# Moving the pieces of a conditioning-vector computation to other steps of the second layer's output projection and feed-forward

## Chip, cores and metric

One core of one Trainium2 chip runs the whole program in one launch. The metric is the device time of one execution in microseconds (us).

## What is computed

The reference is a transformer of three layers on 512 "latent" tokens and 256 "context" tokens, all of width 1024, in float32. Layer 0 is one block, layers 1 and 2 are the two layers of a second block. Each layer is modulated by six vectors of width 1024 that are made from a conditioning vector. Cut to what matters here, for layer 1:

```python
m_lat = split(silu(c) @ ada_w[l] + ada_b[l], 6)       # for the 512 latent tokens
m_ctx = split(silu(c_ctx) @ ada_w[l] + ada_b[l], 6)   # for the 256 context tokens
y = even_mixer(modulate(x, m[0], m[1]), ...)          # two kinds of attention, then @ w_out
x = layer_norm(ALPHA * x + m[2] * y, ln_g[l, 0], ln_b[l, 0])
u = modulate(x, m[3], m[4]) @ w_up                    # 1024 -> 2 x 2816
u = conv_b + sum(shift(u, j) * conv_w[j] for j in range(3))
a, g = split(u, 2)
x = layer_norm(ALPHA * x + m[5] * ((silu(g) * a) @ w_down), ln_g[l, 1], ln_b[l, 1])
```

## The kernel before

Each engine has a program of its own, written out in the order in which it runs: `tensor_program` (TensorE), `vector_program` (VectorE), `scalar_program` (ScalarE), `gpsimd_program` (GpSimd) and `sync_program` (the DMA queue of SyncE, here SP). They meet in semaphores. An instruction that waits holds back everything behind it on its engine or queue.

**Products.** Matrix products with the weights are made as three products of a high and a low part: ScalarE copies a weight block from the staging buffer STG to its high part WH (L1999), VectorE subtracts to get the low part WL (L1769), each in two halves. STG, WH and WL hold two blocks each, used in turn.

**Conditioning.** `ada(first, last)` makes the modulation vectors. Its list ADA has 17 blocks; block 10 is vector 5 of layer 1 (the gate of the feed-forward result), blocks 11 to 15 belong to layer 2. A block is eight *cells* of 128 rows of the weight. For each cell a 512 KB piece of the weight is loaded into one of two halves of ADAW, and VectorE multiplies it by a column of the condition and adds it to ACC (L1363 for cell 0, L1366 for the others), once for the latent vector and, in blocks 10, 11 and 12, once more for the context vector. Blocks 13 to 15 have one vector. Then TensorE sums ACC over the partitions (L642 for a gate, L649 otherwise), and VectorE adds the result to the bias (L1377 for a gate). `ada` is a generator of ten steps a block: eight cells, an empty one and the finish; on TensorE nine empty ones and the matmuls. `step(bg, n)` takes the next n steps at that place of the engine's program. On SP the same list is a generator of loads: eight loads and two empty steps a block, where the load of a cell waits until VectorE has used the cell two before it (L536). Block 10 alone is loaded by GpSimd (`row_blocks`, L2445), under the same rule.

**Layer 1's output projection** (`w_out`) runs over six token tiles, latent tiles 2 to 5 and then context tiles 0 and 1. TensorE makes two halves of 24 matmuls a tile. VectorE multiplies by the gate (L1738), adds the old x (L1744), and does the layer norm of the tile before (L1671 to L1683, with ScalarE in between). GpSimd adds the norm's bias (L2509) and makes low parts (L2530).

**Layer 1's feed-forward** (`ffn`) runs over the 34 *items* of `PLAN[1]`: 22 "up" items (one of 22 pairs of 128 columns of `w_up`) and 12 "down" items, in the order up 0, 1; down 2, 3; up 4 to 7; down 8, 9; up 10 to 13; down 14, 15; up 16 to 19; down 20, 21; up 22 to 25; down 26, 27; up 28 to 31; down 32, 33. An up item is 48 matmuls of 512 columns for the latent tokens and 48 of 256 for the context tokens. ScalarE (L2299), VectorE (L1858, L1861), ScalarE (L2307), GpSimd (L2608), ScalarE (L1999, AH) and VectorE (L1866, AL) turn each result into the input of the down items. On VectorE and ScalarE item p starts with the split of item p+1's weights. At the end of an item VectorE, TensorE and SP each take steps of `ada`. SP's part, which the lines of the diff do not touch, is this:

```python
def ffn(L, bg):
    ...
    fetch(0)
    for pi in range(len(PLAN[L])):
        if pi + 1 < len(PLAN[L]):
            fetch(pi + 1)
        step(bg, 0 if L == 1 and pi < 2 else 2)
    step(bg, 100)
```

`fetch(p)` (L525) loads item p's 1 MB of weights into STG once the split of item p-2 is done. SP starts with block 11 here, and its first two loads wait for cells 6 and 7 of block 10.

Of the kernel before, what the change touches and what calls it, by code (L numbers as in the profile page):

```python
# [504 lines left out]
    return 2 if p == 0 else 1 if p <= 10 else 0  # L505


def has_turn(L, u):
    return UNITS[L][u][2] not in ("v", "vb")

# [106 lines left out]
def tensor_program(k, e, w):  # L617
# [302 lines left out]
    def w_out(L, bg):  # L920
        for x in (k.dv_end, k.ac_end, k.pl_end):
            w.wait_ge(*x(("att", L)))
        for i, n in out_order(L):
            tt = WOUT_TT[L][i]
            xh, xl = k.out_parts(L, i)
            b = take(("wo", L, tt, n))
            for c in range(8):
                wh, wl = k.out_weights(L, n, c // 4)
                x = slice(c * P, (c + 1) * P)
                w.wait_ge(*k.ac_xh((L, tt, c // 4)))  # L930
                w.wait_ge(*k.dv_wolo((L, n, c // 4, c % 4 // 2)))
                e.matmul(PS[:, b, :], xh[:, x], wh[:, c % 4, :], start=c == 0, stop=False)
                e.matmul(PS[:, b, :], xh[:, x], wl[:, c % 4, :], start=False, stop=False)
                w.wait_ge(*(k.pl_xl if L == 1 else k.dv_xl)((L, tt, c // 4)))
                m = e.matmul(PS[:, b, :], xl[:, x], wh[:, c % 4, :], start=False, stop=c == 7)  # L935
            m.then_inc(*k.pe_wout.up((L, tt) if n else (L, tt, 0)))
            freed[b] = [k.dv_yg(("wo", L, tt, n))]
            if n:
                step(bg, 3 if L == 0 else (3, 1, 1, 1, 0, 0)[i])

    def ffn(L, bg):
        F, plan, chunks, groups = k.ff[L], PLAN[L], CHUNKS[L], GROUPS[L]
        HH, HL = k.halves(L)
        for gi, (vec, tts) in enumerate(groups):
            for c in range(8):
                b = take(("fx", L, gi, c))
                for i, tt in enumerate(tts):
                    w.wait_ge(*k.mid_ready(L, tt))
                    m = e.transpose(PS[:, b, i * P:(i + 1) * P], k.x(tt)[:, c * P:(c + 1) * P], ident)
                m.then_inc(*k.pe_xt.up(("f", L, gi, c)))  # L950
                freed[b] = [k.dv_y(("fx", L, gi, c)) if c % 2 else k.ac_y(("fx", L, gi, c))]

        def up(pi, gi, wh, wl):
            T = len(groups[gi][1]) * P

            def three(b, j, c, first, last):
                h_, l_ = wh[:, c, j * P:(j + 1) * P], wl[:, c, j * P:(j + 1) * P]
                e.matmul(PS[:, b, 0:T], h_, HH[gi][:, c, :], start=first, stop=False)  # L958
                e.matmul(PS[:, b, 0:T], h_, HL[gi][:, c, :], start=False, stop=False)  # L959
                return e.matmul(PS[:, b, 0:T], l_, HH[gi][:, c, :], start=False, stop=last)  # L960

            if pi == 0:
                bs = [take(("up", L, pi, gi, j)) for j in range(2)]
                for c in range(8):
                    w.wait_ge(*k.dv_lo(("fx", L, gi, c)))
                    w.wait_ge(*k.dv_wlo((L, pi, c // 4)))
                    for j in range(2):
                        m = three(bs[j], j, c, c == 0, c == 7)
                        if c == 7:
                            m.then_inc(*k.pe_up.up((L, pi, gi, j)))  # L970
            else:
                bs = []
                for j in range(2):
                    bs.append(take(("up", L, pi, gi, j)))
                    for c in range(8):
                        w.wait_ge(*k.dv_wlo((L, pi, c // 4)))
                        m = three(bs[j], j, c, c == 0, c == 7)
                    m.then_inc(*k.pe_up.up((L, pi, gi, j)))
            if L == 0:
                freed[bs[0]], freed[bs[1]] = [k.ac_y((L, pi, gi))], [k.dv_y((L, pi, gi))]  # L980
            else:
                freed[bs[0]], freed[bs[1]] = [k.dv_y((L, pi, gi, 0))], [k.dv_y((L, pi, gi, 1))]

        def down(pi, gi, tt, b, c, n, us):
            wh, wl = k.split(L, pi)
            w.wait_ge(*k.dv_lo((L, max(p for p in ups if p < pi), gi)))
            AH, AL = k.acts(L, us)[gi]
            s = slice((tt - groups[gi][1][0]) * P, (tt - groups[gi][1][0] + 1) * P)
            for i in range(n):
                ah, al = AH[:, c + i, s], AL[:, c + i, s]  # L990
                first, last = c + i == 0, c + i == len(us) - 1
                w.wait_ge(*k.dv_wlo((L, pi, int(i >= n // 2))))
                e.matmul(PS[:, b, :], ah, wh[:, i, :], start=first, stop=False)  # L993
                e.matmul(PS[:, b, :], ah, wl[:, i, :], start=False, stop=False)  # L994
                m = e.matmul(PS[:, b, :], al, wh[:, i, :], start=False, stop=last)  # L995
            return m

        ups = [pi for pi, q in enumerate(plan) if q[0] == "up"]
        for pi, q in enumerate(plan):
            us = chunks[q[1]]  # L1000
            if q[0] == "up":
                wh, wl = k.split(L, pi)
                for gi in range(len(groups)):
                    up(pi, gi, wh, wl)
                step(bg, 2)
                continue
            _, g, h, c0, n = q
            c = c0 - us[0]
            if g < len(chunks) - 1:
                if c == 0:  # L1010
                    bs = {tt: take(("down", L, g, h, tt)) for _, tts in groups for tt in tts}
                for gi, (vec, tts) in enumerate(groups):
                    for tt in tts:
                        m = down(pi, gi, tt, bs[tt], c, n, us)
                        if c + n == len(us):
                            m.then_inc(*k.pe_down.up((L, g, h, tt)))
                            freed[bs[tt]] = [k.dv_yg((L, g, h, tt))]
                        elif (gi, tt) == (len(groups) - 1, tts[-1]):
                            m.then_inc(*k.pe_down.up((L, pi)))
            elif h == 1:  # L1020
                for gi, (vec, tts) in enumerate(groups):
                    for tt in tts:
                        for hh in range(2):
                            b = take(("down", L, g, hh, tt))
                            m = down(pi - 1 + hh, gi, tt, b, 0, n, us)
                            m.then_inc(*k.pe_down.up((L, g, hh, tt)))
                            freed[b] = [k.dv_yg((L, g, hh, tt))]
            step(bg, 2)
        step(bg, 100)

    bg = ada(0, 1)
# [316 lines left out]
def vector_program(k, e, w):  # L1348
# [354 lines left out]
    def w_out(L, bg):  # L1703
# [21 lines left out]
        for h in range(2):  # L1725
            for i in range(2):
                out_weights_low(L, 1, h, i)
        step(bg, 2 if L else 4)
        for i, tt in enumerate(WOUT_TT[L]):
            for n in range(2):  # L1730
                gi, slot = 0 if tt >= 2 else 2, (2 * i + n) % 4
# [16 lines left out]
            if late is not None:  # L1748
                after(late)
            late = tt  # L1750
            step(bg, 2 if L == 0 else int(i < 4))
        after(late)

    def ffn(L, bg):
# [81 lines left out]
        for pi, q in enumerate(plan):  # L1836
# [30 lines left out]
            else:  # L1867
# [6 lines left out]
                elif h == 1:  # L1874
# [5 lines left out]
                            residual(g, 1, tt)  # L1880
                            late = tt
                    after(late)
            step(bg, 2)
        step(bg, 100)

    for tt in ALL:
# [539 lines left out]
def gpsimd_program(k, e, w):  # L2426
# [84 lines left out]
    def w_out(L, blocks):  # L2511
# [10 lines left out]
        if L:  # L2522
# [10 lines left out]
            if L == 1:  # L2533
                low(0)
                low(1)
            step(blocks, 2)
            for i in range(len(tts)):
                if L == 1 and i + 2 < len(tts):
                    low(i + 2)
                if i:  # L2540
                    layer_norm("a", L, tts[i - 1])
                step(blocks, int(i < 4))
            return

        def spill(tt):
# [14 lines left out]
            step(blocks, 2)  # L2560
        spill(LAT[-1])

    def ffn(L):
        F, plan, chunks, groups = k.ff[L], PLAN[L], CHUNKS[L], GROUPS[L]
        ups, at = ups_of(L), {x: i for i, x in enumerate(residuals(L))}
        n_ys = 4
# [34 lines left out]
        for pi, q in enumerate(plan):  # L2601
            if q[0] == "up":
                for gi, (vec, tts) in enumerate(groups if L else ()):
                    T, i = len(tts) * P, ups.index(pi)
                    y = [F["TMP"][:, tmp_place(L, i, gi, j) * 512:tmp_place(L, i, gi, j) * 512 + T] for j in range(2)]
                    w.wait_ge(*k.ac_gate((L, pi, gi)))
                    w.wait_ge(*k.dv_y((L, pi, gi, 0)))
                    e.tensor_tensor(y[1], y[1], y[0], ALU.mult).then_inc(*k.pl_gate.up((L, pi, gi)))  # L2608
                if L == 1 and pi == ups[-1]:
                    w.wait_ge(*k.pe_up((1, pi, 1, 1)))  # L2610
                    gains("f", 1)
# [38 lines left out]
    e.drain().then_inc(*k.pl_end.up(("att", 0)))  # L2650
    w_out(0, blocks)
    e.drain().then_inc(*k.pl_end.up(("wo", 0)))
    ffn(0)
    e.drain().then_inc(*k.pl_end.up(("ff", 0)))

    for L in (1, 2):
# [15 lines left out]
        e.drain().then_inc(*k.pl_end.up(("att", L)))  # L2672
        w_out(L, blocks)
        e.drain().then_inc(*k.pl_end.up(("wo", L)))
        ffn(L)
        e.drain().then_inc(*k.pl_end.up(("ff", L)))
    for s in k.out_st:
        w.wait_ge(*s())
# [129 lines left out]
```

## Time and profile before

| | |
|---|---|
| time, three runs | 2691.16, 2692.49, 2693.51 us (median 2692.49) |
| profiled execution | 2691.16 us, its span 2689.2 us |
| TensorE matmuls busy | 2426.3 us, 90% of the span |
| VectorE busy | 1643.1 us, 61% |
| ScalarE busy | 973.2 us, 36% |
| GpSimd busy | 383.2 us, 14% |
| layer 1's output projection | about 1276 to 1375 us of the span |
| layer 1's feed-forward | about 1387 to 1960 us |

All times inside the program are counted from the start of the span. In the rows PE is TensorE, DVE VectorE, ACT ScalarE, POOL GpSimd, and SPq SyncE's queue; L12 is line 12 of the kernel. Matmuls are pipelined, so the spacing of their starts counts, not their length.

### The profile page before, as it was taken

What the parts mean: (1) busy time and instruction counts of PE and PEld (TensorE: products, weight loads), DVE (VectorE), ACT (ScalarE), POOL (GpSimd) and SP (SyncE); (2) the same over time, 40 slices, a digit from 0 to 9 for tenths busy, and PEclk for the clock granted to TensorE, in tenths of its full rate; (3) what the DMA queues carried; (4) which work ended last, traced back from release to release, by engine and by line L of the source; (5) the groups of instructions that cost most, each with busy time, mean ns of one, the idle gap of its engine ahead of it and who ended that gap; (6) DMA issues with size and microseconds to landing.
All of it is one profiled execution on the core that took longest, in us unless ns stands there. A gap on an engine that the chain in (4) does not pass through costs nothing.

```text
span 2689.2 us, 33501 instructions
## 1 busy us (share of the span) xinstructions
PE 2426.3 (90%) x13322; PEld 1964.8 (73%) x13322; DVE 1643.1 (61%) x2754; ACT 973.2 (36%) x1766; POOL 383.2 (14%) x363
## 2 busy tenths in 40 slices
PE   5998899999989899988969999999968998999995
PEld 5875567778877777655758888888857776878774
DVE  3538586565675642887778665654464976645355
ACT  1425453422212421766242232332332763424232
POOL 0010102100021000000410213212231001101122
PEclk9999999999999899999979999999979998999997
DMA  6212014643543221100313323322212111422221
GB/s 235 67 62 92 16 57 172 241 147 136 173 141 126 95 77 62 34 29 15 134 32 123 113 92 128 127 81 91 79 47 71 33 66 60 157 94 89 76 86 47
DMA packets 79067, 255.47 MB, mean 95 GB/s; under 512 B 5697, under 2 KB 10433, under 8 KB 70465
## 3 DMA queue, kind: packets, MB, share of 16 engines
q1 hardware_dynamic: 65088, 203.44, 22.1%
q0 software_dynamic: 12528, 45.62, 4.9%
q10 hardware_dynamic: 1296, 4.28, 0.4%
q8 instruction: 106, 1.74, 0.3%
q14 instruction: 49, 0.39, 0.0%
HBM read 243.88 MB, written 9.44 MB: 94 GB/s over the span
## 4 chain that ended last, share of the span: by engine, by line
PE 69%; DVE 12%; ACT 6%; issue 5%; POOL 2%; DMA 0%; DVEq 0%; POOLq 0%; ACTq 0%
PE PS L958 10%; PE PS L960 10%; PE PS L959 10%; PE PS L993 5%; PE PS L994 5%; PE PS L995 5%; PE PS L826 3%; PE PS L729 3%; PE PS L726 3%; PE PS L727 3%; PE PS L839 2%; PE PS L868 2%; ACT HT L2138 2%; DVE SM L1568 1%; PE PS L935 1%
## 5 line engine op out<-in xcount | busy, mean ns | idle before, releaser
L958 PE MATMUL PS<-HH,WH 128*128 128x512 f32 x1056 | 417.3, 395 | 6.3 <-DVE WL L1769 4.7
L959 PE MATMUL PS<-HL,WH 128*128 128x512 f32 x1056 | 414.4, 392 | 0.0
L960 PE MATMUL PS<-HH,WL 128*128 128x512 f32 x1056 | 414.0, 392 | 0.0
L1999 ACT ACTIVATE WH<-STG 128x1024 fp32r<-128x1024 f32 (+1 forms) x204 | 198.9, 1022 | 330.7 <-PE PS L995 256.2
L993 PE MATMUL PS<-WH,AH 128*128 128x512 f32 x616 | 247.9, 402 | 37.8 <-DVE AL L1866 24.2
L1769 DVE TENSOR_TENSOR WL<-STG,WH 128x1024 fp32r<-128x1024 f32 (+1 forms) x204 | 239.3, 1214 | 63.5 <-ACT WH L1999 63.0
L1366 DVE SCALAR_TENSOR_TENSOR ACC<-ADAW,CS,ACC 128x1024 f32<-128x1024 f32 x182 | 245.4, 1386 | 17.4 <-DMA ADAW<-in_w_ada 14.9
L994 PE MATMUL PS<-WL,AH 128*128 128x512 f32 x616 | 245.3, 398 | 0.0
L995 PE MATMUL PS<-WH,AL 128*128 128x512 f32 x616 | 244.6, 397 | 0.0
L958 PEld LDWEIGHTS PS<-HH,WH 128*128 128x128 f32 x1056 | 200.7, 190 | 48.9 <-issue 5.8
L959 PEld LDWEIGHTS PS<-HL,WH 128*128 128x128 f32 x1056 | 200.7, 190 | 41.9 <-issue 0.7
L960 PEld LDWEIGHTS PS<-HH,WL 128*128 128x128 f32 x1056 | 200.2, 190 | 42.3
L2591 POOL TENSOR_TENSOR X<-X,LOW 128x512 f32<-128x512 f32 x110 | 154.3, 1417 | 481.1 <-DVE LOW L1783 481.0
L726 PE MATMUL PS<-PW,HTH 128*128 128x512 f32 (+3 forms) x528 | 201.7, 382 | 21.5 <-ACT HTH L1999 12.1
L2138 ACT ACTIVATE HT<-PS,SM 128x768 f32<-128x768 f32 (+3 forms) x224 | 177.6, 793 | 77.9 <-DVE SM L1568 67.1
L729 PE MATMUL PS<-PW,HTL 128*128 128x512 f32 (+3 forms) x528 | 200.5, 380 | 3.1 <-DVE HTL L1403 3.0
L727 PE MATMUL PS<-PW,HTH 128*128 128x512 f32 (+3 forms) x528 | 198.5, 376 | 0.0
L993 PEld LDWEIGHTS PS<-WH,AH 128*128 128x128 f32 x616 | 119.1, 193 | 67.5 <-issue 42.9
L2299 ACT ACTIVATE TMP<-PS,COLS 128x512 f32<-128x512 f32 (+1 forms) x132 | 91.8, 701 | 205.3 <-PE PS L960 205.0
L2608 POOL TENSOR_TENSOR TMP<-TMP 128x512 f32<-128x512 f32 x66 | 72.6, 1100 | 649.4 <-ACT TMP L2307 649.4
L826 PE MATMUL PS<-REG 64*128 64x256 f32 (+2 forms) x768 | 131.8, 463 | 33.4 <-ACT HT L2138 12.4
L1866 DVE TENSOR_TENSOR AL<-TMP,AH 128x512 fp32r<-128x512 f32 x88 | 55.0, 625 | 173.5 <-ACT AH L1999 173.5
(205 smaller groups left out, 4399.6 us busy)
## 6 DMA issues: line engine op xcount, KB each, us to landing
STG<-in_w_up SPq DMA_DIRECT2D x66, 1024.0 KB, 6.8
ADAW<-in_w_ada SPq DMA_DIRECT2D x104, 512.0 KB, 4.0
STG<-in_w_down SPq DMA_DIRECT2D x20, 1024.0 KB, 5.1
ADAW<-in_w_ada POOLq DMA_DIRECT2D x32, 512.0 KB, 4.2
STG<-in_w_ffn_out SPq DMA_DIRECT2D x10, 1024.0 KB, 6.8
STG<-in_ev_w_in SPq DMA_DIRECT2D x8, 1024.0 KB, 5.1
spill<-X POOLq DMA_DIRECT2D x14, 512.0 KB, 5.0
STG<-in_w_in SPq DMA_DIRECT2D x6, 1024.0 KB, 5.5
```

The costliest lines, as they stand in the source:

```text
L726: e.matmul(PS[:, b, 0:n], hh[:, c, s], wh[:, i, :], start=c == 0, stop=False)
L727: e.matmul(PS[:, b, 0:n], hh[:, c, s], wl[:, i, :], start=False, stop=False)
L729: m = e.matmul(PS[:, b, 0:n], hl[:, c, s], wh[:, i, :], start=False, stop=c == 7)
L958: e.matmul(PS[:, b, 0:T], h_, HH[gi][:, c, :], start=first, stop=False)
L959: e.matmul(PS[:, b, 0:T], h_, HL[gi][:, c, :], start=False, stop=False)
L960: return e.matmul(PS[:, b, 0:T], l_, HH[gi][:, c, :], start=False, stop=last)
L993: e.matmul(PS[:, b, :], ah, wh[:, i, :], start=first, stop=False)
L994: e.matmul(PS[:, b, :], ah, wl[:, i, :], start=False, stop=False)
L995: m = e.matmul(PS[:, b, :], al, wh[:, i, :], start=False, stop=last)
L1366: e.scalar_tensor_tensor(out=a, in0=raw, scalar=k.CS[:, col:col + 1], in1=a, op0=ALU.mult, op1=ALU.add).then_inc(*k.dv_ada.up((i, c, v)))
L1769: e.tensor_tensor(lo[:, x], raw[:, x], hi[:, x].bitcast(F32), ALU.subtract).then_inc(*k.dv_wlo.up((L, pi, i)))
L2138: e.activation(k.att[L]["HT"][:, at * 768:at * 768 + nk], k.scores(name, n)[:, 0:nk], ACT.Exp, bias=k.small("att", n), scale=sign, accum_o ...
```

## The change

The steps of blocks 10 to 15 are taken at other places, on VectorE, TensorE and GpSimd. In layer 1's output projection VectorE took two cells ahead of the tiles and one after each of the first four; now it takes none ahead and one after each of the first five. In layer 1's feed-forward the three engines' numbers of steps after items 0, 1 and 2 were 2, 2 and 2 on VectorE and TensorE; now they are 2, 3 and 0. GpSimd loads the last cell of block 10 in the feed-forward. Layers 0 and 2 keep their steps, and `sync_program` is as before.

```diff
+def ffn_steps(L, pi):
+
+    return (2, 3, 0)[pi] if L == 1 and pi < 3 else 2
...
@@ tensor_program, w_out
-                step(bg, 3 if L == 0 else (3, 1, 1, 1, 0, 0)[i])
+                step(bg, 3 if L == 0 else int(i < 5))
...
@@ tensor_program, ffn (after an up item, and after a down item)
-                step(bg, 2)
+                step(bg, ffn_steps(L, pi))
...
-            step(bg, 2)
+            step(bg, ffn_steps(L, pi))
...
@@ vector_program, w_out
-        step(bg, 2 if L else 4)
+        if L == 0:
+            step(bg, 4)
         for i, tt in enumerate(WOUT_TT[L]):
...
-            step(bg, 2 if L == 0 else int(i < 4))
+            step(bg, 2 if L == 0 else int(i < 5))
...
@@ vector_program, ffn
-            step(bg, 2)
+            step(bg, ffn_steps(L, pi))
...
@@ gpsimd_program, w_out
-            step(blocks, 2)
             for i in range(len(tts)):
...
-                step(blocks, int(i < 4))
+                step(blocks, int(i < 5))
...
@@ gpsimd_program, ffn
-    def ffn(L):
+    def ffn(L, blocks):
...
                     e.tensor_tensor(y[1], y[1], y[0], ALU.mult).then_inc(*k.pl_gate.up((L, pi, gi)))
+                step(blocks)
```

## Rows read from the trace of the kernel before

**Rows 1.** Windows, feed-forward of layer 1 (busy time and count of PE, PEld, DVE, ACT, POOL; clock; DMA).
```profile
1387.00:1958.00 571.00, 564.28 (x2980) 486.45 (x2979) 341.61 (x461) 172.20 (x256) 123.22 (x102) 0.98 0.29 99
```

**Rows 2.** Who waited for whom, TensorE, 1425 to 1958 us (total, times, longest).
```profile
PE PS L993 <- DVE WL L1769: 2.8, 1, 2.8
PE PS L993 <- DVE G L1377: 2.6, 1, 2.6
```

**Rows 3.** VectorE in time, output projection (start, length, instruction, idle before).
```profile
1289.81 1.40 DVE L1363 TENSOR_SCALAR ACC<-ADAW,CS 128x1024 f32<-128x1024 f32 x2
...
1300.86 0.69 DVE L1738 TENSOR_TENSOR REG<-PS,G 128x512 f32<-128x512 f32 x1 [7.25 <-PE PS L935]
...
1305.07 2.47 DVE L1366 SCALAR_TENSOR_TENSOR ACC<-ADAW,CS,ACC 128x1024 f32<-128x1024 f32 x2
...
1347.04 4.62 DVE L1366 SCALAR_TENSOR_TENSOR ACC<-ADAW,CS,ACC 128x1024 f32<-128x1024 f32 x2
...
1359.80 2.34 DVE L1744 SCALAR_TENSOR_TENSOR X<-REG 128x512 f32<-128x512 f32 x1
```

**Rows 4.** TensorE in time: item 1's two halves, gate, item 2; end of item 6.
```profile
1403.70 0.40 PE L958 MATMUL PS<-HH,WH 128*128 128x512 f32 x1
...
1414.60 0.28 PE L958 MATMUL PS<-HHc,WH 128*128 128x256 f32 x1
...
1420.36 3.60 PE L642 MATMUL PS<-ACC,CON 128*128 128x512 f32 x8
1426.51 0.76 PE L993 MATMUL PS<-WH,AH 128*128 128x512 f32 x1 [2.55 <-DVE G L1377]
...
1495.78 2.19 PE L649 MATMUL PS<-CON,ACC 128*128 128x1 f32 x18
```

**Rows 5.** VectorE in time: ends of items 1 to 3, item 4, two later ends.
```profile
1424.87 2.47 DVE L1377 TENSOR_TENSOR G<-G,PS 128x512 f32<-128x512 f32 x4
...
1441.44 2.35 DVE L1769 TENSOR_TENSOR WL<-STG,WH 128x1024 fp32r<-128x1024 f32 x2
...
1451.67 4.87 DVE L1366 SCALAR_TENSOR_TENSOR ACC<-ADAW,CS,ACC 128x1024 f32<-128x1024 f32 x4
...
1458.72 0.74 DVE L1858 SCALAR_TENSOR_TENSOR TMP<-PS,COLS,TMP 128x511 f32<-128x511 f32 x1
...
1464.43 0.69 DVE L1866 TENSOR_TENSOR AL<-TMP,AH 128x512 fp32r<-128x512 f32 x1 [2.73 <-ACT AH L1999]
...
1469.03 4.86 DVE L1366 SCALAR_TENSOR_TENSOR ACC<-ADAW,CS,ACC 128x1024 f32<-128x1024 f32 x4
...
1550.13 5.90 DVE L1366 SCALAR_TENSOR_TENSOR ACC<-ADAW,CS,ACC 128x1024 f32<-128x1024 f32 x4
...
1710.08 2.67 DVE L1366 SCALAR_TENSOR_TENSOR ACC<-ADAW,CS,ACC 128x1024 f32<-128x1024 f32 x2
```

**Rows 6.** SP's queue in time: loads of two cells, then of item 5's weights.
```profile
1439.15 2.72 SPq L536 DMA_DIRECT2D ADAW<-in_w_ada  x2
1441.92 0.43 SPq L525 DMA_DIRECT2D STG<-in_w_up  x1
```

**Rows 7.** Loads issued 1438 to 1444 us, then one at 1611 us (KB, us to landing).
```profile
ADAW<-in_w_ada SPq DMA_DIRECT2D x2, 512.0 KB, 3.9
STG<-in_w_up SPq DMA_DIRECT2D x1, 1024.0 KB, 6.7
...
STG<-in_w_down SPq DMA_DIRECT2D x1, 1024.0 KB, 7.8
```

**Rows 8.** ScalarE in time: start of item 4, the split of item 5's weights.
```profile
1448.66 2.01 ACT L1999 ACTIVATE WH<-STG 128x1024 fp32r<-128x1024 f32 x2 [10.27 <-DMA STG<-in_w_up]
```

**Rows 9.** TensorE in time after a wait, layer 2's feed-forward.
```profile
2365.05 0.77 PE L993 MATMUL PS<-WH,AH 128*128 128x512 f32 x1 [6.02 <-DVE AL L1866]
...
2368.17 0.40 PE L994 MATMUL PS<-WL,AH 128*128 128x512 f32 x1
```

**Rows 10.** Windows, right after that wait (the clock is the third number from the end).
```profile
2365.00:2367.00 2.00, 1.95 (x5) 1.60 (x6) 1.95 (x2) 0.96 (x2) 0.00 (x0) 0.50 0.00 0
```

More of the change, by code:

```diff
@@ L2652, in gpsimd_program @@
     e.drain().then_inc(*k.pl_end.up(("wo", 0)))
-    ffn(0)
+    ffn(0, iter(()))
     e.drain().then_inc(*k.pl_end.up(("ff", 0)))
@@ L2674, in gpsimd_program @@
         e.drain().then_inc(*k.pl_end.up(("wo", L)))
-        ffn(L)
+        ffn(L, blocks)
         e.drain().then_inc(*k.pl_end.up(("ff", L)))
```

## Prediction, made before the changed kernel ran

> **What bounds the kernel now.** I read the page for the shares, then the windows over layer 1, then the waits of TensorE there, and last the instructions of each engine in order of time, because the change only moves work. In the feed-forward TensorE's matmuls are busy 564 of 571 us [rows 1], and from item 2 on it waits hardly at all, 2.6 and 2.8 us being its longest waits [rows 2]. The reader should see that this stage is bound by TensorE as long as weights arrive in time. In the output projection it is another matter: VectorE is idle for 7.25 us before the first tile's gate and then works through to the end of the stage with only short waits inside a layer norm [rows 3], so there each instruction of VectorE after 1300.86 us counts, and none before.
>
> Lengths I use. An up item takes 10.9 us for the latent half (1403.70 to 1414.60) and 5.8 us for the context half, 16.7 together [rows 4]; the 512-column matmul thus goes at 0.227 us, which makes a down item of four column blocks (72 of them) 16.3 us and items 2 and 3 (36) 8.2 us each.
>
> **Output projection.** Ahead of the tiles two cells go; they lay in front of the 7.25 us idle [rows 3], so that gains nothing. After tile 0 VectorE now does cell 0 (1.40 for both vectors) where it did cell 2 (2.47): 1.1 us less [rows 3]. After the fifth tile it gets a cell it did not have. There the norm's bias addition of GpSimd runs at the same time, as it does after tile 3, where the two instructions take 4.62 us in place of 2.47; the addition of x that now suffers beside GpSimd (2.34 where an undisturbed one is 0.69, by the shorter neighbours) is then freed of it [rows 3]. So 4.6 less 1.65, 3.0 us more. Net **+1.9 us**, on the path: item 0 waits for what VectorE does after its last norm. Bounds: 1.4 (cell undisturbed, 2.47 less 1.07) and 3.5 (nothing freed).
> A sentence of the Trainium skill bears on this (GPSIMD Engine Reference, Specifications): GpSimd's access to SBUF is shared with VectorE and contends with VectorE instructions that have two SBUF inputs. The trace agrees with 4.62 against 2.47 us for the same two instructions [rows 3]; were it otherwise the net would be 1.4.
>
> **The gate of item 2.** Block 10's cells 6 and 7 were done after item 0, now 5 and 6 are, and cell 7 after item 1. TensorE takes the gate's matmuls (3.60 us) at the end of item 1 and before item 2, and they need cell 7. Before, they started at once at 1420.36, then TensorE waited 2.55 us for the gate's first two additions, which VectorE began at 1424.87 when it had done item 1's tail, and item 2 began at 1426.51 [rows 4, 5]. Now VectorE does cell 7 first (2.5 us from 1424.87), the first matmuls can start at 1426.2 after the latent half of it, and the last ends 3.6 us later, at 1429.8. Item 2 then starts at about 1430.1: **+3.6 us**. Lower bound 2.5 (the cell alone), upper 5.5 (the matmuls at half clock for their first part).
>
> **What SP does, the large term.** SP's program is not changed: from item 2 on it issues two loads of cells after each weight load, and the load of cell c+2 waits until VectorE has used cell c. VectorE now uses each cell of blocks 11 to 15 one item later. The queue is in order, so the weight load behind those cell loads is late too. Before, cells 0 and 1 of block 11 were done at the end of item 2, at 1441.4, and item 5's weights were issued at 1441.92 [rows 5, 6]: two items ahead of use. Now these cells are done at the end of item 3, and the split of item 5's weights stands at the start of item 4, on ScalarE and VectorE, with item 4's results behind it. The row of ScalarE shows that it does stop there for a load (10.27 us, for the same item 5), then under cover of item 3 [rows 8]. Three loads of every block meet this: those for items 5, 6, 7; 10, 11, 12; 15, 16, 17; 20, 21, 22; 25, 26, 27. The other two in five are issued with an item to spare, since SP's two empty steps come then.
>
> Let E(p) be VectorE's end of item p, cells included. A late load is issued 0.5 us after E(p) (1441.44 to 1441.92), lands 6.7 us later with two-vector blocks and 7.8 with one-vector blocks, where the cell load is closer ahead of it [rows 5 to 7]; half a split is 1.0 on ScalarE and 1.2 on VectorE [rows 5, 8]. So TensorE may start item p+2 at **E(p)+9.4** (one vector: 10.5). VectorE goes on: second half of the split, then 10.3 us of chain (1458.72 to 1469.03), then cells, 4.8 or 2.6 us [rows 5]; so **E(p+1) = E(p)+25.7** (24.6) if item p+1 is up, against 16.7 on TensorE. If it is down, six gate products of 0.69 replace the chain: E(p)+18.4 for one vector, against 16.3. The first down item after an up item needs the first low part of it, 6.4 us into the chain (1465.1): E(p)+18.1. Without a late load E is 4.5 us (1420.36 to 1424.87) plus cells after TensorE's end of an up item [rows 4, 5]. Counting from TensorE's end of the item named:
>
> Block 11 (from item 3). Without cells in item 2 VectorE ends item 3's products some 3.7 us after TensorE, plus 3.7 of cells: E(3)=7.4. Item 5 may start at 16.8 (wait 0.1), E(4)=33.1, item 6 at 42.5 against 33.5 (9.0), E(5)=58.8, item 7 at 68.2 against 59.2 (9.0), E(6)=84.5. Item 7 ends at 84.9, the block's 32 small matmuls at 0.12 [rows 4] end at 88.8, and item 8's input is ready at 84.5+2.4+6.4=93.3 (4.5). Together 22.6.
> Block 12 (item 8). E(8)=4.4; E(9)=16.3+0.7+5.9=22.9, the cells being slowed by GpSimd [rows 5]; items 10 and 11 are in time. E(10)=48.6, item 12 at 58.0 against 49.7 (8.3); E(11)=74.3, item 13 at 76.5 against 74.7 (1.8). Together 10.1.
> Block 13 (item 13). E=7.1, item 15 at 17.6 against 16.3, item 16 at 36.0 against 33.9, item 17 at 54.4 against 52.7: 5.1.
> Block 14 (item 18). E=7.1, item 20's input at 25.2 against 16.7 (8.5), item 21 0.7, item 22 2.1: 11.3.
> Block 15 (item 23). Item 25 0.9, E(24)=31.7, item 26's input at 49.8 against 34.3 (15.5), item 27 0.7: 17.1.
> The five give **+66.2 us**.
>
> **Clock.** After a wait of 6.02 us TensorE was granted 0.50 of full speed, the 1.2 GHz level [rows 10], and seven matmuls took 3.1 us instead of 1.6 [rows 9]: 1.5 us a wait, hidden where VectorE is what TensorE waits for next. It remains once in blocks 11, 12, 14 and 15: **+6** (bounds 0 and 12).
>
> Sum: 1.9+3.6+66.2+6 = 77.7. On the profiled execution's 2691.2 us (2.0 outside its span; the median of the runs is 1.3 higher) this is **2769 us**.
>
> Bounds of the large term: landing enters some 12 times. A weight load can't land sooner than the 3.9 us of the half-sized ones [rows 7]; 2.8 us less each gives about 34 less, 2735. One us more gives 2781, two 2793.
> The Trainium skill (DMA: Bandwidth & Descriptors, Anatomy of one DMA) fits a DMA issued by GpSimd as about 2.0 us plus bytes at 436 GB/s. For 1 MB that is an estimate of 4.4 us, where the row has 6.7 behind two cell loads [rows 7]. By the page's figure the whole would be about 2741; the trace decides.
>
> **Rivals.**
> *Short landing.* In a wait nothing but two cell loads is under way, and the weights could land nearly as fast as the 512 KB pieces. For: the 3.9 us. Against: the 6.7 us was measured behind just such a pair [rows 6, 7]. About 2738. 7 in 100.
> *The loads stay hidden.* ScalarE's 10.27 us stop cost nothing before [rows 8]; if the stops fit beside items of 16.7 us, only 1.9+3.6 remain: 2697, within 0.2%. Against: 9.4 plus a lag of 7 eats the whole item already, and the lag grows. 8 in 100.
> *Faster.* With no cells in item 2 VectorE, which in items 4 to 6 works with hardly a pause, gains 3.7 us on TensorE, and the late waits of the feed-forward (2.55, 2.8, each with 1.5 of slow clock) [rows 2, 9] might go: 8.4 less against 1.9 more, 2685. It decides only if neither cell 7 nor a load is waited for. 4 in 100.
> *Worse.* Landings near 9 us, or cells slowed by GpSimd throughout: above 2795. 5 in 100.
> The forecast: 76 in 100, within 2750 to 2790.
>
> **Numbers.** 2769; the range 2735 to 2795 takes in the short landing's upper part and leaves the hidden, the faster and the worse case out. A change under 0.2% (5.4 us) is about what can't be told here. Faster 4, same 8, slower 88 in 100.
>
> **What would show it.** After the change: SP's weight load for item 5 issued after the cells of item 3, not of item 2; ScalarE waiting for STG before L1999 some 13 times; TensorE idle before L958 "from DVE WL" twice by about 9 us near items 6 and 7, and before L993 "from DVE AL" by about 8 and 15 us at items 20 and 26; L642 waiting some 6 us for L1366; the feed-forward 70 to 80 us longer, its PEclk lower, the projection 2 us longer; layers 0 and 2 alike. I am wrong if weight loads are issued as early as before, or if ScalarE's waits on them stay off TensorE's path.

## The result, and the profile after the change

| | before | after |
|---|---|---|
| time, median of four runs (range) | 2693.0 us (2691.2 to 2695.6) | 2785.5 us (2784.2 to 2786.7) |
| span of the profiled execution | 2689.2 us | 2791.0 us |
| TensorE matmuls busy | 2426.3 us, 90% | 2458.8 us, 88% |

The changed kernel takes 1.034 times as long (95% interval 1.0325 to 1.0361): 92.5 us more (88 to 97), where the prediction said 77.7 more. The profiled execution of the changed kernel (2793.0 us) lies 7.5 above its own median, and is already 4.8 us late where layer 1's output projection begins, in code that is the same in both. So places are compared below by how much the shift grows from one to the next, and sizes are taken from timed runs where there are any. Most lines of the changed kernel have numbers 5 or 6 higher: L958 is L963, L993 is L998, L642 is L647, L1366 is L1371, L1769 is L1775, L1783 is L1789, L1866 is L1872, L1999 is L2005.

The window over the feed-forward answers to [rows 1]: 93 us longer for almost the same matmuls, the mean clock 0.92 where it was 0.98.

```profile
1389.00:2053.00 664.00, 585.95 (x2966) 499.70 (x2965) 354.91 (x469) 173.85 (x265) 130.33 (x101) 0.92 0.25 86
```

The waits of TensorE from 1425 to 2060 us (total, times, longest) answer to [rows 2], whose two waits, of 2.6 and 2.8 us, were the longest there.

```profile
PE PS L963 <- DVE WL L1775: 29.3, 6, 8.9
PE PS L998 <- DVE AL L1872: 24.7, 3, 15.8
PE PS L998 <- DVE LOW L1789: 9.0, 3, 3.7
PE PS L647 <- DVE ACC L1371: 5.9, 1, 5.9
PE PS L998 <- DVE TMP L1867: 3.6, 1, 3.6
```

The reader should see waits for the low parts of weights (WL), for the input of a down item (AL, and TMP before it), for a free PSUM bank (LOW), and for cell 7 of the gate (ACC). Behind all but the last stands one cause. The waits of ScalarE from 1400 to 2060 us show it:

```profile
ACT WH L2005 <- DMA STG<-in_w_up: 170.9, 10, 28.3
...
ACT WH L2005 <- DMA STG<-in_w_down: 56.9, 5, 11.9
```

Fifteen loads are late, three in each of five blocks; before, ScalarE stopped once, for 10.27 us [rows 8]. SP's queue in time, the loads of cells and the weights of item 5 and item 6, answers to [rows 6]:

```profile
1462.08 2.72 SPq L541 DMA_DIRECT2D ADAW<-in_w_ada  x2
1464.84 0.43 SPq L530 DMA_DIRECT2D STG<-in_w_up  x1
1488.22 2.72 SPq L541 DMA_DIRECT2D ADAW<-in_w_ada  x2
1490.98 0.43 SPq L530 DMA_DIRECT2D STG<-in_w_up  x1
```

ScalarE could start on item 5's weights at 1472.04, 7.2 us after their issue; its row answers to [rows 8].

```profile
1472.04 2.00 ACT L2005 ACTIVATE WH<-STG 128x1024 fp32r<-128x1024 f32 x2 [21.20 <-DMA STG<-in_w_up]
```

VectorE in time shows the rest of the chain that the prediction wrote as E(p): the cells of item 3 end at 1464.4 and release SP, the split of item 5's weights holds VectorE until 1473.13, then come item 4's results and its cells.

```profile
1461.97 2.48 DVE L1371 SCALAR_TENSOR_TENSOR ACC<-ADAW,CS,ACC 128x1024 f32<-128x1024 f32 x2
1473.13 2.36 DVE L1775 TENSOR_TENSOR WL<-STG,WH 128x1024 fp32r<-128x1024 f32 x2 [8.69 <-ACT WH L2005]
...
1485.71 4.87 DVE L1371 SCALAR_TENSOR_TENSOR ACC<-ADAW,CS,ACC 128x1024 f32<-128x1024 f32 x4
```

The end of those cells, 1490.6, releases the second of the next pair of cell loads and with it item 6's weights at 1490.98. That is the loop: each load waits for the end of VectorE's item, and VectorE's next item waits for the load.

Starts of items on TensorE, before and after, say where the 93 us are. The last column takes off the shift that was there at the row above.

| TensorE starts | before | after | shift | added since the row above |
|---|---|---|---|---|
| item 0 | 1385.54 | 1392.75 | 7.2 | 2.4 beyond the 4.8 at the projection's start |
| item 4 | 1444.34 | 1456.79 | 12.5 | 5.2: gate 4.1, slower clock in item 0 1.1 |
| item 8 (block 11) | 1516.58 | 1554.49 | 37.9 | 25.5 |
| item 14 (block 12) | 1621.56 | 1678.82 | 57.3 | 19.4 |
| item 19 (block 13) | 1705.96 | 1769.34 | 63.4 | 6.1 |
| item 23 (block 14) | 1774.25 | 1853.11 | 78.9 | 15.5 |
| item 28 (block 15) | 1859.22 | 1960.13 | 100.9 | 22.0 |

The last five add up to 88.5. From item 28 on the shift stays. Of the 2.4 at item 0, 0.6 lie ahead of the first tile's gate product, where TensorE ran a few more matmuls at the slow clock; from that product to item 0 the stage takes 86.4 us where it took 84.7.

### The profile page after: what moved, and what is told of

It is laid out like the page before. It is cut to its first block, busy times and chain, and to the rows that moved or that the text cites. A ratio compares the mean times of both kernels' runs of the same rounds, so it can differ in the third digit from the quotient of the medians.

```text
span 2791.0 us, 33501 instructions
## 1 busy us (share of the span) xinstructions
PE 2458.8 (88%) x13322; PEld 1985.4 (71%) x13322; DVE 1651.8 (59%) x2754; ACT 970.8 (35%) x1766; POOL 393.8 (14%) x363
## 4 chain that ended last, share of the span: by engine, by line
PE 57%; DVE 17%; issue 7%; ACT 6%; POOL 4%; DMA 3%; SPq 0%; POOLq 0%; DVEq 0%; ACTq 0%
PE PS L963 7%; PE PS L964 7%; PE PS L965 7%; PE PS L998 3%; PE PS L999 3%; PE PS L1000 3%; PE PS L831 3%; PE PS L734 3%; PE PS L731 3%; PE PS L732 3%; DVE ACC L1371 3%; PE PS L844 2%; PE PS L873 2%; DMA STG<-in_w_up 2%; ACT HT L2144 2%
## 5 line engine op out<-in xcount | busy, mean ns | idle before, releaser
L963 PE MATMUL PS<-HH,WH 128*128 128x512 f32 x1056 | 422.8, 400 | 35.6 <-DVE WL L1775 34.0
L2005 ACT ACTIVATE WH<-STG 128x1024 fp32r<-128x1024 f32 (+1 forms) x204 | 198.9, 1023 | 473.3 <-DMA STG<-in_w_up 220.3
L1775 DVE TENSOR_TENSOR WL<-STG,WH 128x1024 fp32r<-128x1024 f32 (+1 forms) x204 | 242.8, 1231 | 201.1 <-ACT WH L2005 200.6
L998 PE MATMUL PS<-WH,AH 128*128 128x512 f32 x616 | 252.9, 411 | 71.4 <-DVE AL L1872 47.7
L1371 DVE SCALAR_TENSOR_TENSOR ACC<-ADAW,CS,ACC 128x1024 f32<-128x1024 f32 x182 | 252.2, 1424 | 17.8 <-DMA ADAW<-in_w_ada 15.3
L963 PEld LDWEIGHTS PS<-HH,WH 128*128 128x128 f32 x1056 | 203.9, 193 | 80.5 <-issue 36.1
L2596 POOL TENSOR_TENSOR X<-X,LOW 128x512 f32<-128x512 f32 x110 | 163.9, 1509 | 519.0 <-DVE LOW L1789 518.8
L731 PE MATMUL PS<-PW,HTH 128*128 128x512 f32 (+3 forms) x528 | 199.7, 378 | 21.7 <-ACT HTH L2005 12.3
L998 PEld LDWEIGHTS PS<-WH,AH 128*128 128x128 f32 x616 | 121.8, 198 | 102.7 <-issue 73.3
L1872 DVE TENSOR_TENSOR AL<-TMP,AH 128x512 fp32r<-128x512 f32 x88 | 55.0, 625 | 173.4 <-ACT AH L2005 173.4
L844 PE MATMUL PS<-CON,HT 128*128 128x128 f32 x832 | 135.6, 288 | 15.9 <-DVE HT L1610 8.3
```

The costliest lines, as they stand in the source:

```text
L731: e.matmul(PS[:, b, 0:n], hh[:, c, s], wh[:, i, :], start=c == 0, stop=False)
L1371: e.scalar_tensor_tensor(out=a, in0=raw, scalar=k.CS[:, col:col + 1], in1=a, op0=ALU.mult, op1=ALU.add).then_inc(*k.dv_ada.up((i, c, v)))
L1775: e.tensor_tensor(lo[:, x], raw[:, x], hi[:, x].bitcast(F32), ALU.subtract).then_inc(*k.dv_wlo.up((L, pi, i)))
```

## The experiments

Each was timed beside the kernel before on the same chip; a difference of times goes against that kernel's median there.

**SP's cell loads one item later.** The changed kernel, with SP's steps moved by the one item by which VectorE's cells were moved:

```diff
-            step(bg, 0 if L == 1 and pi < 2 else 2)
+            step(bg, 0 if L == 1 and pi < 3 else 2)
```

> The changed kernel with one number of SyncE's program changed, so that its loads of cells for blocks 11 to 15 also start one item later (after item 3). Theory A (weight loads queued behind late cell loads): only the projection's 1.9 and the gate's 4 to 5 us stay, so 2697 to 2701, about 86 us below the changed kernel. Theory B (the moved steps themselves delay VectorE and TensorE): the time stays at about 2785.

Measured: 2702.32 us, ratio 1.0029 (1.0019 to 1.0040), 8.8 us above before; just above the expected 2697 to 2701 (the interval of the 8.8 is 5 to 11). This is everything of the change except the late loads, so these cost 92.5 - 8.8 = 83.7 us. The waits of TensorE after 1425 us are back to the gate, the 2.8 us of [rows 2], and nothing else over 1 us within the feed-forward. SP's queue in time shows item 5's weights issued at 1438.59 with no cell load in front:

```profile
1438.59 0.33 SPq L530 DMA_DIRECT2D STG<-in_w_up  x1
1458.10 2.72 SPq L541 DMA_DIRECT2D ADAW<-in_w_ada  x2
1460.86 0.43 SPq L530 DMA_DIRECT2D STG<-in_w_up  x1
```

**The steps of VectorE and TensorE after item 2 put back.** The changed kernel with the other side of the same mismatch undone:

```diff
-    return (2, 3, 0)[pi] if L == 1 and pi < 3 else 2
+    return (2, 3, 2)[pi] if L == 1 and pi < 3 else 2
```

> The changed kernel with two steps of VectorE and TensorE put back after item 2 (2, 3, 2 in place of 2, 3, 0); SyncE as in both kernels. Theory A: cells are used as early as before, weight loads are in time, 2697 to 2701. A theory that freeing item 2 helps VectorE: slower than the run with SyncE's loads moved. Theory B: near 2785.

Measured: 2702.51 us, ratio 1.0030 (1.0019 to 1.0040), the same as the one before it. So neither side is bad by itself; what costs is that the two lists stand one item apart.

**The mismatch alone, in the kernel before.** Nothing of the change, only SP's steps one item earlier:

```diff
-            step(bg, 0 if L == 1 and pi < 2 else 2)
+            step(bg, 0 if L == 1 and pi < 1 else 2)
```

> The kernel before with one number changed: SyncE's loads of cells start after item 1 in place of item 2, VectorE and TensorE as before. Theory A: weight loads for items 4, 5, 6, 9, 10, 11 and so on are now late, 80 to 115 us slower, near 2790. Theory B: no change, 2693.

Measured: 2794.72 us, ratio 1.0370 (1.0354 to 1.0386), 101.2 us more. One number in SP's program gives the whole slowdown, and some more. The waits of TensorE have the same three kinds as in the changed kernel:

```profile
PE PS L993 <- DVE AL L1866: 35.1, 4, 14.7
PE PS L958 <- DVE WL L1769: 29.6, 5, 7.3
PE PS L993 <- DVE LOW L1783: 9.6, 3, 4.2
```

Against the changed kernel AL is 10.4 us longer, while the 3.6 of TMP are gone; all these waits together are 7.7 us longer, which is part of the 17.5 us between 101.2 and the 83.7 of the late loads there. Here the late loads are one item earlier against the order of up and down items; that this is why was not tried.

**The projection's part alone.** The kernel before, with one cell ahead of the tiles and one after each of the first five, in VectorE and GpSimd, so that no step of the feed-forward moves:

```diff
-        step(bg, 2 if L else 4)
+        step(bg, 1 if L else 4)
...
-            step(bg, 2 if L == 0 else int(i < 4))
+            step(bg, 2 if L == 0 else int(i < 5))
```

> The kernel before with only one cell ahead of the projection's tiles and one after each of the first five (1 and 1,1,1,1,1,0); the feed-forward as before. The added cell beside GpSimd's bias addition costs 4.6 less 1.65 of relief: 3.0 us, 2696. Rival: the end of the projection has slack, 2693.

Measured: 2697.92 us, ratio 1.0013 (1.0004 to 1.0022), 4.4 us more, with an interval of 1 to 6. The expected 3.0 lies in it, and the trace has it more closely: from the first tile's gate product to item 0 this kernel takes 87.5 us (1302.71 to 1390.20) where the kernel before takes 84.7 (1300.86 to 1385.54), 2.8 more.

**The gate's part, with one cell less in the projection.** The kernel before, with two cells ahead, one after each of three tiles and three steps after item 1, so that cell 7 comes after item 1 and blocks 11 to 15 stay where they were (GpSimd's loads of block 10 move along):

```diff
-                step(bg, 3 if L == 0 else (3, 1, 1, 1, 0, 0)[i])
+                step(bg, 3 if L == 0 else (3, 1, 1, 0, 0, 0)[i])
...
-            step(bg, 2)
+            step(bg, ffn_steps(L, pi))   # 3 for layer 1's item 1, else 2
...
-            step(bg, 2 if L == 0 else int(i < 4))
+            step(bg, 2 if L == 0 else int(i < 3))
```

> The kernel before with the projection's last cell taken out (2 and 1,1,1,0,0,0) and cell 7 of block 10 after item 1 (steps 2, 3, 2), SyncE untouched. Gate: plus 4 to 5 us as in the changed kernel's trace; projection: one cell beside GpSimd less, minus about 3 us. Together plus 1 to 2 us, 2694 to 2695; in the trace TensorE waits about 6 us before the gate's matmuls. Rival (the gate's wait is hidden by what follows): minus 3, 2690.

Measured: 2696.67 us, ratio 1.0013 (1.0004 to 1.0021), 3.7 us more, with an interval of 1 to 6, in which the expected 1 to 2 lie. The trace shows both parts at about the expected size. From the first tile's gate product to item 0 it takes 81.9 us (1303.28 to 1385.14) for 84.7, so the cell that is gone gives 2.8 back. From item 1 to item 4 it takes 44.3 us (1403.64 to 1447.97) for 40.6, 3.7 more for the gate. Together that is 0.9; the rest of the 3.8 us by which its span is longer lies ahead of the first tile's gate product (2.4) and in slower matmuls of item 0 (0.4), neither of which the edit touches. TensorE in time has the gate as in the changed kernel, eight matmuls behind a wait for ACC:

```profile
1426.33 5.42 PE L647 MATMUL PS<-ACC,CON 128*128 128x512 f32 x8 [5.87 <-DVE ACC L1371]
```

**The other way.** If cells ahead of the tiles are hidden and cells after them are not, more should go ahead. The kernel before, with four ahead and one after each of two tiles, in VectorE and GpSimd:

```diff
-        step(bg, 2 if L else 4)
+        step(bg, 4)
...
-            step(bg, 2 if L == 0 else int(i < 4))
+            step(bg, 2 if L == 0 else int(i < 2))
```

> The kernel before with four cells ahead of the projection's tiles and one after each of the first two (4 and 1,1,0,0,0,0); feed-forward and SyncE untouched. The 7.25 us of idle ahead of the first tile holds the two more cells (5 us), and two cells of 4.6 us leave the chain behind it: minus 6 to 9 us less what GpSimd's additions then cost elsewhere, 2685 to 2688. Rival: TensorE and ScalarE take over as bound of the projection, no more than minus 2, 2691.

Measured: 2689.27 us, ratio 0.9987 (0.9978 to 0.9996), 3.7 us less: quicker than both kernels, by less than the 0.2% that I took as the bound of what can be told, though the interval leaves out 1. The gain is smaller than expected, since cells 2 and 3 wait for their loads ahead of the first tile. VectorE in time, and TensorE's first matmul of item 0:

```profile
1300.87 4.87 DVE L1366 SCALAR_TENSOR_TENSOR ACC<-ADAW,CS,ACC 128x1024 f32<-128x1024 f32 x4 [4.83 <-DMA ADAW<-in_w_ada]
1305.66 0.68 DVE L1738 TENSOR_TENSOR REG<-PS,G 128x512 f32<-128x512 f32 x1
```

```profile
1383.48 0.77 PE L958 MATMUL PS<-HH,WH 128*128 128x512 f32 x1 [1.62 <-ACT TMP L2273]
```

The first tile's gate product starts at 1305.66, 4.8 us later than in [rows 3], and item 0 still starts 2.1 us sooner than its 1385.54: from that product on the two cells less are worth 6.9 us (77.8 for 84.7).

**Late loads in part of the blocks.** Two complements of the changed kernel, by SP's steps alone: late loads only in blocks 11 and 12, and only in blocks 13 to 15.

```diff
-            step(bg, 0 if L == 1 and pi < 2 else 2)
+            step(bg, 0 if L == 1 and (pi < 2 or pi == 12) else 2)
```

> The changed kernel with the late weight loads left only in the down projections of blocks 11 and 12 of layer 1 (the adaLN loads are asked for later from block 13's second item on); gate and projection stay as changed. Theory A, the blocks' delays add up as the changed kernel's starts show them (25.5 for block 11 and 19.4 for block 12, 44.9 together), with some 9 us for projection, gate and the clock around them: 2745 to 2750 us, some 54 above the kernel before. Theory B, the prediction's own sizes (22.6 and 10.1, 3 of clock, 9 for the rest): near 2738. Rival: the delays are not additive, since a block that is late carries VectorE's lag into the next, and the saving by mending three blocks is over their 43.6 us: under 2735. The waits of TensorE for down items 4 to 6 and 10 to 12 should stand as in the changed kernel, those from item 14 on for late weights should be gone.

```diff
-            step(bg, 0 if L == 1 and pi < 2 else 2)
+            step(bg, 2 if L != 1 else 0 if pi < 3 else 4 if pi == 12 else 2)
```

> The complement: late weight loads left only in blocks 13 to 15 of layer 1; gate and projection stay as changed. Theory A (the sizes that the changed kernel's starts show, 6.1 + 15.5 + 22.0 = 43.6, and some 9 us for the rest): 2744 to 2749 us. Theory B (the prediction's own sizes, 5.1 + 11.3 + 17.1 = 33.5, 3 of clock, 9 for the rest): near 2738. Rival: not additive, blocks 13 to 15 are late mainly because 11 and 12 were: under 2735. The waits in the middle of the down items (for the bank, LOW) should be there at two of the three places of the changed kernel, items 21 and 27.

Measured: 2743.55 us (ratio 1.0186, 1.0171 to 1.0202) and 2743.86 us (1.0189, 1.0172 to 1.0206), 50.0 and 50.3 above before. Both lie just under the ranges of theory A and 5 to 6 above theory B. Less the 8.8 that the change costs without late loads, blocks 11 and 12 cost 41.2 and blocks 13 to 15 cost 41.5. Together 82.7, against 83.7 with all five: the blocks' delays add up as far as intervals of some 4 us on each time can tell, and the rival of a lag that is carried from block to block, which asked for less than 2735, has fallen. TensorE's waits of the first (1425 to 2060 us) keep the weights' part, those of the second the inputs' and the banks':

```profile
PE PS L963 <- DVE WL L1775: 29.1, 6, 8.9
...
PE PS L998 <- DVE TMP L1867: 3.7, 1, 3.7
```

```profile
PE PS L998 <- DVE AL L1872: 23.4, 3, 14.8
...
PE PS L998 <- DVE LOW L1789: 6.9, 3, 3.6
```

The second was expected to wait for a bank at two places, items 21 and 27; it does so at three, 3.6 us at item 15, 1.0 at 21 and 2.2 at 27.

## Why the prediction came near, and what it mis-sized

The mechanism held: loads issued an item late, TensorE waiting for them. The sum was 14.8 us too small, 11.5 of them in the late loads with their clock (72.2 predicted, 83.7 timed) and 3.3 in the projection and the gate (5.5 predicted, 8.8 timed, with an interval of 5 to 11 that holds the 5.5). The term that was mis-sized is the clock: the prediction put it at 6 us with bounds 0 and 12, and the traces have some 20 to 23 us of slower matmuls. The waits add up to what the recurrence E(p) gave, though not each stands where it put it.

**What bounds the kernel.** Held. With the loads in time the feed-forward runs as before: from item 4 to item 28 the shift grows by 0.3 us in the version with SP's loads one item later. A cell more in the projection cost 2.8 us from the first gate product to item 0, and a cell less gave 2.8 back.

**Output projection, 1.9 us.** Direction and instructions held. Cell 0 took 1.40 after tile 0, and the added cell stands beside GpSimd like the one before it. VectorE in time answers to [rows 3]:

```profile
1306.31 0.69 DVE L1744 TENSOR_TENSOR REG<-PS,G 128x512 f32<-128x512 f32 x1 [11.62 <-PE PS L940]
...
1310.50 1.40 DVE L1368 TENSOR_SCALAR ACC<-ADAW,CS 128x1024 f32<-128x1024 f32 x2
...
1351.42 4.63 DVE L1371 SCALAR_TENSOR_TENSOR ACC<-ADAW,CS,ACC 128x1024 f32<-128x1024 f32 x2
...
1363.47 4.56 DVE L1371 SCALAR_TENSOR_TENSOR ACC<-ADAW,CS,ACC 128x1024 f32<-128x1024 f32 x2
```

4.56 us was forecast as 4.6. From the first tile's gate product to item 0 the stage grew by 1.8 us in the trace (86.44 for 84.68), and by 1.7 to 1.8 in the four other traces with this change of the projection. The term was right. The Trainium skill's sentence on the SBUF access that GpSimd shares with VectorE (GPSIMD Engine Reference, Specifications) agrees with the new cell too, 4.56 us against 2.47.

**The gate, 3.6 us.** The wait for cell 7 came as forecast (5.89 us; "some 6"). TensorE in time answers to [rows 4]:

```profile
1434.73 5.88 PE L647 MATMUL PS<-ACC,CON 128*128 128x512 f32 x8 [5.89 <-DVE ACC L1371]
1440.04 0.79 PE L998 MATMUL PS<-WH,AH 128*128 128x512 f32 x1
```

The value chosen left out the slow clock, which the text had kept as the upper bound: the eight matmuls took 5.3 us from start to item 2 instead of 3.6, the mean clock over them being 0.58. From item 1 to item 2 the change adds 5.2 us in the trace (28.02 between their starts against 22.81). Items 2 and 3 give 1.1 back (16.75 us long against 17.83), since the clock granted over their first 3.5 us is now 1.00 where it was 0.57. The net is 4.1 in this trace and 3.7 to 4.1 in the five other versions with the gate moved. So 3.6 was near because two omissions, the slow matmuls and what items 2 and 3 give back, went against each other, which is luck.

**Late loads, 66.2 us, with 6 of clock.** The condition (E(p) releases SP), the three loads a block and most places of the waits held. What failed is the size. The table sets the growth of each block in the trace against the forecast, and splits it into what TensorE waited more than before and the rest, which is matmuls that stand further apart:

| block | forecast: waits | trace: waits | forecast: clock | trace: longer matmuls | trace: growth |
|---|---|---|---|---|---|
| 11 | 22.6 | 21.7 | 1.5 | 3.7 | 25.5 |
| 12 | 10.1 | 10.3 | 1.5 | 9.1 | 19.4 |
| 13 | 5.1 | 4.2 | 0 | 1.9 | 6.1 |
| 14 | 11.3 | 11.2 | 1.5 | 4.3 | 15.5 |
| 15 | 17.1 | 17.9 | 1.5 | 4.1 | 22.0 |
| sum | 66.2 | 65.4 | 6 | 23.1 | 88.5 |

The trace is of an execution above the median, and the timed runs have 83.7. The traces of the two versions with late loads in part of the blocks say the same: from item 4 to item 28 the two together grow by 82.8 us (82.7 timed), 62.7 of it waits and 20.1 longer matmuls.

*The clock.* The prediction took 1.5 us from the matmuls after one wait [rows 9], counted it once in four blocks, and held it hidden elsewhere. In the trace ten waits of 2.4 us and more come from late loads, and the thirty matmuls behind each take 1.5 to 3.0 us longer than at their usual spacing of 0.23, 21 us together. In windows of 2.5 to 5.1 us behind these waits the granted clock is 0.50 or 0.57. TensorE in time after the wait before item 6, and a window there:

```profile
1500.04 0.77 PE L963 MATMUL PS<-HH,WH 128*128 128x512 f32 x1 [8.62 <-DVE WL L1775]
1500.61 0.63 PE L964 MATMUL PS<-HL,WH 128*128 128x512 f32 x1
1501.03 0.63 PE L965 MATMUL PS<-HH,WL 128*128 128x512 f32 x1
```

```profile
1500.00:1503.60 3.60, 3.56 (x9) 2.82 (x10) 3.53 (x5) 0.92 (x2) 0.00 (x0) 0.50 0.00 0
```

Where VectorE decides the next start, such time does not lengthen the item but shortens the wait after it. So the sums of waits agree in part by luck: the recurrence had VectorE too early in one place and missed a wait in another, and it left out that slower matmuls use up some of the wait. The two places follow.

*VectorE in a down item.* The term E(9)=22.9 took item 9's end at TensorE's pace plus 5.9 of cells. But VectorE starts item 9 with the split of item 10's weights, and that load too was late, issued behind the cells of item 8. VectorE in time:

```profile
1587.16 2.36 DVE L1775 TENSOR_TENSOR WL<-STG,WH 128x1024 fp32r<-128x1024 f32 x2 [8.65 <-ACT WH L2005]
1589.44 3.07 DVE L1789 TENSOR_TENSOR LOW<-PS,G 128x512 f32<-128x512 f32 x5
1592.84 0.69 DVE L1789 TENSOR_TENSOR LOW<-PS,G 128x512 f32<-128x512 f32 x1 [0.33 <-POOL X L2596]
1593.45 8.32 DVE L1371 SCALAR_TENSOR_TENSOR ACC<-ADAW,CS,ACC 128x1024 f32<-128x1024 f32 x4
```

TensorE ended item 9 at 1589.19; only then does VectorE come to the six products, and GpSimd's additions of them then run beside the cells, which take 8.32 us where [rows 5] had 5.90. VectorE is done at 1601.8, 12.6 behind TensorE, where the recurrence had 6.6. Hence waits of 4.5 and 5.8 at items 11 and 12, where it had none and 8.3, and 1.8 at item 13, where there is none. With 5.2 us of longer matmuls in items 11 and 12 this makes most of block 12's 19.4.

*A wait that I had not seen.* TensorE can start the second item of a pair of down items only when VectorE's products of the first have freed PSUM banks, and these stand behind the split of the second one's weights, which is late. At the start of items 15, 21 and 27 it stops for that. TensorE in time at item 15, then windows around that stop (the last three numbers are clock, DMA share and GB/s):

```profile
1699.07 0.77 PE L998 MATMUL PS<-WH,AH 128*128 128x512 f32 x1 [3.69 <-DVE LOW L1789]
...
1701.34 0.63 PE L1000 MATMUL PS<-WH,AL 128*128 128x512 f32 x1
```

```profile
1697.00:1699.00 2.00, 0.00 (x0) 0.00 (x0) 2.00 (x5) 0.00 (x0) 1.90 (x2) 0.90 0.00 0
1699.00:1701.50 2.50, 2.43 (x6) 1.98 (x7) 2.22 (x3) 0.00 (x0) 2.50 (x3) 0.50 0.00 0
```

VectorE in time shows why:

```profile
1694.06 2.36 DVE L1775 TENSOR_TENSOR WL<-STG,WH 128x1024 fp32r<-128x1024 f32 x2 [9.45 <-ACT WH L2005]
1696.34 3.07 DVE L1789 TENSOR_TENSOR LOW<-PS,G 128x512 f32<-128x512 f32 x5
```

It came out of the held split of item 15's weights only at 1694.06 + 2.36 = 1696.4, and its fourth product, at 0.61 each, ended at 1698.8; my recurrence had item 15 wait for the split alone. The three are 9.0 us by the list of waits, and each is followed by matmuls at half clock. So the pairs of down items 14 and 15, 20 and 21, 26 and 27, which my forecast lengthened by 3.4, 2.8 and 0.7, grew by 5.3, 7.3 and 6.4 by the starts of the items around them, of which 10.0 us together are longer matmuls. The great waits themselves were right: 8.62 and 8.88 at items 6 and 7 (9.0 each forecast), 8.61 at item 20 (8.5), 15.81 at item 26 (15.5).

**Landing.** Item 5's weights became usable 7.2 us after their issue (6.7 in [rows 7]), those of item 6 after 6.6 and of item 7 after 8.7; none of the fifteen took less than 5.8. The medians of all the feed-forward's weight loads are 7.4 (w_up) and 7.9 (w_down) where they were 6.8 and 7.8. So the row of before was near the right price, and the short landing is refuted. By the Trainium skill (DMA: Bandwidth & Descriptors, Anatomy of one DMA) 1 MB is an estimate of 4.4 us for a DMA issued by GpSimd; these landings, of loads issued by SP, differ from it.

**Rivals.** *The loads stay hidden* fell with the 65.4 us that TensorE waited behind ScalarE's fifteen stops, and with the version with SP's steps moved. *Faster* fell on both of its conditions. *Worse*, above 2795, was not met; one of its two parts was, in that cells were slowed by GpSimd, at item 9. Of the "what would show it" list, the 13 waits of ScalarE were 15, and the feed-forward grew by more than the 70 to 80 us named.

## What to carry to other kernels

When two engines take steps from the same list, the number of steps each has taken at a given item is a contract; before moving steps on one, count both lists at every place where a queue in order holds something else behind such a wait. Here one item of mismatch cost 84 us while moving both lists together cost 9. In a recurrence of this kind, write down for every item of each type what the consuming engine does first, and how far the producer may run ahead before its buffers are full; both things that the recurrence had wrong were of that sort. And give each wait the slower matmuls behind it: they were the larger error here, 20 us and more where 6 were counted.

## What the runs showed of the hardware that was not expected

- A short wait costs twice. After 3.69 us without a matmul the granted clock was 0.50 over the next 2.5 us; after 2.43 us at item 27 it was 0.57 over 3.6 us; the gate's eight matmuls, after 5.89 us, took 5.3 us for the 3.6 that they took without a wait before them. The second price is not fixed: the same wait of 2.78 us late in the feed-forward is followed by matmuls 0.43 us apart in the kernel before and 0.23 apart in the version with late loads only in blocks 11 and 12. Here is each, the kernel before first:

```profile
1931.93 0.77 PE L993 MATMUL PS<-WH,AH 128*128 128x512 f32 x1 [2.78 <-DVE WL L1769]
1932.49 0.63 PE L994 MATMUL PS<-WL,AH 128*128 128x512 f32 x1
1932.91 0.63 PE L995 MATMUL PS<-WH,AL 128*128 128x512 f32 x1
```

```profile
1985.49 0.47 PE L998 MATMUL PS<-WH,AH 128*128 128x512 f32 x1 [2.78 <-DVE WL L1775]
1985.80 0.39 PE L999 MATMUL PS<-WL,AH 128*128 128x512 f32 x1
1986.03 0.39 PE L1000 MATMUL PS<-WH,AL 128*128 128x512 f32 x1
```

- Four VectorE instructions of one form took 4.87 us with GpSimd idle, 5.90 with GpSimd busy for 2.26 us of them, and 8.32 with GpSimd busy for 7.24 us.
- Two executions can be 4.8 us apart in code that is the same: a shift of a few us between two traces says something only as its growth from place to place. So measured, one cell more or less in the projection is +2.8 and -2.8 us, where the timed differences had intervals 5 us wide.
